# mLSTM and S5 woven into one stage with four PSUM banks each, S5's table of turns moved into the input projection

## The diff under test

`mlstm` and `s5` no longer open stages of their own. Each returns five generators, one per engine, which yield numbers; `weave` emits the instructions of both in the order of these numbers into one program per engine. mLSTM has banks 0 to 3 and S5 banks 4 to 7, with waits where a bank is used again. Buffers are placed anew so that both fit. The table `turn`, with the steps ahead of it, is made at the end of `s5_parameters`, in the input projection, whose loop now takes two steps of it per group from `v_end` on. In mLSTM the Exp and Ln of the gates stand ahead of the Silu, and the absolute value of the gates between the two halves of the convolution. The state recurrence stands ahead of the product of scores. GpSimd issues the Toeplitz copies, which SyncE did before.

```diff
 # s5_parameters, at its end
+    for n, stored in enumerate(sem["space"]):
+        dve.wait_ge(stored, 16 * (2 * TT // 4))
+    w, w2 = (p_("w_re"), p_("w_im")), (p_("re"), p_("im"))
+    cmul(*w, p_("cos"), p_("s_full"), p_("cos"), p_("s_full"), p_("u"), p_("v"))
...
+    for n in (1, 2, 4, 8, 16, 32, 64):
+        more = min(n, C - 1 - n)
...
+        tt(re, u_t, v_t, ALU.subtract)
+        if n >= 16:
+            yield
...
+        tt(im, u_t, v_t, ALU.add)
+        yield
 # in_projection, vector
                     if g == 9 or g > 16:
                         next(parameters, None)
+                    if g >= v_end:
+                        next(parameters, None)
 # mlstm: programs become generators (the number is the place in the woven order)
+    def scalar(act):
+        yield 3
+        for g in range(4):
+            act.wait_ge(sem["kv"], g + 1)
...
+        yield 9
+        act.wait_ge(sem["gate"], 1)
+        act.activation(tmp[:, 0, :], tmp[:, 0, :], ACT.Exp, scale=-1.0).then_inc(sem["act"], 1)
+        act.wait_ge(sem["act"], 1)
+        act.activation(tmp[:, 1, :], tmp[:, 0, :], ACT.Ln, bias=1.0).then_inc(sem["act"], 1)
+        yield 13
+        for j in range(HP):
+            act.wait_ge(sem["conv"], 4 * (j + 1))
+            act.activation(cT[:, j, :], cT[:, j, :], ACT.Silu, bias=V("conv_b", j)).then_inc(sem["silu"], 1)
...
+        yield 40
+        act.wait_ge(k.toeplitz, 16 * S5_L)
 # s5
-            def _(sp):
-                sp.wait_ge(sem["km"], 4)
-                sp.wait_ge(sem["zero"], 1)
-                for s in range(S5_L):
-                    sp.dma_start(T[rows, :, s * S5_C:], Km[:, :, 0:(S5_L - s) * S5_C]).then_inc(sem["toep"], 16)
+    def gpsimd(pool):
...
+        yield 26
+        pool.wait_ge(sem["km"], 4)
+        pool.wait_ge(sem["zero"], 2)
+        for s in range(S5_L):
+            pool.dma_start(T[rows, :, s * S5_C:], Km[:, :, 0:(S5_L - s) * S5_C]).then_inc(sem["toep"], 16)
+def weave(*programs):
+    marks = {p: next(p) for p in programs}
+    while marks:
+        p = min(marks, key=marks.get)
+        mark = next(p, None)
+        if mark is None:
+            del marks[p]
+        else:
+            marks[p] = mark
+
+def mlstm_and_s5(k):
+    with k.stage() as st:
+        bank = [st.psum(f"mixer_bank{i}", [P, HALF]) for i in range(8)]
+        s5_sync, s5_gpsimd, s5_scalar, s5_vector, s5_tensor = s5(k, st, bank[4:8])
+        m_sync, m_gpsimd, m_scalar, m_vector, m_tensor = mlstm(k, st, bank[0:4])
+        with st.block() as block:
+            @block.sync
+            def _(sp):
+                weave(m_sync(sp), s5_sync(sp))
...
-                mlstm(k)
-                s5(k)
+                mlstm_and_s5(k)
```

More of the change, by code:

```diff
@@ L658, in mlstm @@
     Q4 = NC // 4
-    with k.stage() as st:
[L662 to L697, removed]
@@ new lines, in mlstm @@
+    ring = k.ring
+    cT, mqT, mkT = (ring[:, n * 2048:(n + 1) * 2048].rearrange("p (j t) -> p j t", j=HP) for n in range(3))
+    interB = k.spare[0][:, 2048:4096].rearrange("p (j t) -> p j t", j=HP)
+    cmB = ring[:, 6144:8192].rearrange("p (c l) -> p c l", l=L)
+    kw = k.spare[0][:, 0:2048].rearrange("p (c l) -> p c l", l=L)
+    v1, state, upd = (ring[:, 8192 + n * 2080:8192 + (n + 1) * 2080].rearrange("p (c e) -> p c e", e=DH + 1) for n in range(3))
+    wts = st.sbuf("mlstm_weights", [P, HP, 3, P])
@@ new lines, in mlstm @@
+    gi = st.sbuf("gi", [HC, L])
+    gf = st.sbuf("gf", [HC, L])
+    tmp = st.sbuf("gate_tmp", [HC, 2, L])
+    cum = st.sbuf("cum", [HC, L])
+    rel = st.sbuf("rel", [HC, L])
+    cmax = st.sbuf("cmax", [HC, L])
+    zero = st.sbuf("zero", [HC, L])
+    gm = st.sbuf("gm", [HC, 8])
+    inter = st.sbuf("inter", [HC, L])
+    dup = st.sbuf("dup", [HC, 4, 2, L])
+    row = st.sbuf("row", [M_H, 4, NC + 1])
+    col = st.sbuf("col", [P, 4, HP, NC])
+    hn = upd
+    sq = kw
+    stat = st.sbuf("h_stat", [P, 4, HP * NC])
@@ new lines, in mlstm @@
+    dram = {n: k.nc.dram_tensor(n, sh, F32, kind="Internal").ap() for n, sh in (
+        ("gate_dram", [2 * M_H, S]), ("gm_dram", [2, HC]), ("m_dram", [2, HC]), ("cmax_dram", [M_H, S]),
+        ("inter_dram", [M_H, S]))}
+    sem = {n: st.sem("m_" + n) for n in (
+        "weights_in gates_out gates_in gm_out gm_in m_out m_in cm_out inter_out cm_in inter_in pad bias "
+        "act gate pool conv silu qk qk_act kv kv_act kv_dve cols cols_dve s_done ew qi u_done u_evac states "
+        "o_done o_evac h_done hT_done y den").split()}
@@ new lines, in mlstm, with V, sync @@
+    k.inputs_used = sem["kv"], sem["conv"]
+    vec = k.vec
+    def V(name, j):
+        a = VECS[name][0] + j
+        return vec[:, a:a + 1]
+    def sync(sp):
+        yield 0
+        sp.dma_start(wts[:, :, :, :], k.w["mlstm_w"]).then_inc(sem["weights_in"], 16)
+        yield 2
+        sp.wait_ge(sem["bias"], 1)
+        sp.dma_start(dram["gate_dram"], k.gateT[:, :]).then_inc(sem["gates_out"], 16)
+        sp.wait_ge(sem["gates_out"], 16)
+        gd = dram["gate_dram"]
+        sp.dma_start(gi[:, :], gd[0:M_H, :].rearrange("h (c l) -> (h c) l", l=L)).then_inc(sem["gates_in"], 16)
+        sp.dma_start(gf[:, :], gd[M_H:, :].rearrange("h (c l) -> (h c) l", l=L)).then_inc(sem["gates_in"], 16)
+        yield 14
+        sp.wait_ge(sem["gate"], 6)
+        for i in range(2):
+            sp.dma_start(dram["gm_dram"][i:i + 1, :].rearrange("a n -> n a"), gm[:, i:i + 1]).then_inc(sem["gm_out"], 16)
+        sp.wait_ge(sem["gm_out"], 32)
+        for i in range(2):
+            sp.dma_start(row[:, i, 0:NC], dram["gm_dram"][i, :].rearrange("(h c) -> h c", c=NC)).then_inc(sem["gm_in"], 16)
+        sp.wait_ge(sem["gate"], 7)
+        for i in range(2):
+            sp.dma_start(dram["m_dram"][i, :].rearrange("(h c) -> h c", c=NC), row[:, 2, i:i + NC]).then_inc(sem["m_out"], 16)
+        sp.wait_ge(sem["m_out"], 32)
+        for i in range(2):
+            sp.dma_start(gm[:, 2 + i:3 + i], dram["m_dram"][i:i + 1, :].rearrange("a n -> n a")).then_inc(sem["m_in"], 16)
+        yield 29
+        sp.wait_ge(sem["gate"], 8)
+        sp.dma_start(dram["cmax_dram"].rearrange("h (c l) -> (h c) l", l=L), cmax[:, :]).then_inc(sem["cm_out"], 16)
+        sp.wait_ge(sem["cm_out"], 16)
+        for q in range(2):
+            sp.dma_start(cmB[q * DH:(q + 1) * DH, :, :].rearrange("p (j c) l -> p j (c l)", j=HP),
+                         bcast_rows(dram["cmax_dram"], q, HP)).then_inc(sem["cm_in"], 16)
+        sp.wait_ge(sem["act"], 4)
+        sp.dma_start(dram["inter_dram"].rearrange("h (c l) -> (h c) l", l=L), inter[:, :]).then_inc(sem["inter_out"], 16)
+        sp.wait_ge(sem["inter_out"], 16)
+        for q in range(2):
+            sp.dma_start(interB[q * DH:(q + 1) * DH, :, :], bcast_rows(dram["inter_dram"], q, HP)).then_inc(sem["inter_in"], 16)
@@ new lines, in gpsimd @@
+    def gpsimd(pool):
+        yield 0
+        pool.memset(zero[:, :], 0.0).then_inc(sem["pad"], 1)
+        pool.memset(v1[:, :, DH:DH + 1], 1.0).then_inc(sem["pad"], 1)
+        pool.memset(state[:, :, :], 0.0).then_inc(sem["pad"], 1)
+        pool.memset(row[:, 2, 0:1], 0.0).then_inc(sem["pad"], 1)
+        yield 39
+        pool.wait_ge(sem["ew"], 1)
+        for q in range(2):
+            part = cmB[q * DH:(q + 1) * DH, :, :]
+            pool.affine_select(out=part, in_=part, compare_op=ALU.is_ge, fill=NEG, base=0,
+                               pattern=[[0, HP * NC], [1, L]], channel_multiplier=-1).then_inc(sem["pool"], 1)
@@ new lines, in scalar @@
+    def scalar(act):
+        yield 3
+        for g in range(4):
+            act.wait_ge(sem["kv"], g + 1)
+            act.activation(v1[:, 8 * g:8 * g + 8, 0:DH], bank[g][:, :].rearrange("p (c e) -> p c e", e=DH),
+                           ACT.Copy).then_inc(sem["kv_act"], 1)
+        yield 9
[7 more added lines that the diff above has]
+            act.activation(cT[:, j, :], cT[:, j, :], ACT.Silu, bias=V("conv_b", j)).then_inc(sem["silu"], 1)
+        yield 24
+        for g in range(8):
+            dst = (mqT, mkT)[g // 4]
+            act.wait_ge(sem["qk"], g + 1)
+            act.activation(dst[:, (g // 2) % 2, (g % 2) * HALF:(g % 2 + 1) * HALF], bank[g % 4][:, :], ACT.Copy,
+                           scale=(DH ** -0.5, 1.0)[g // 4]).then_inc(sem["qk_act"], 1)
+        yield 30
+        act.wait_ge(sem["gate"], 9)
+        act.activation(dup[:, 1, 0, :], rel[:, :], ACT.Exp, bias=gm[:, 4:5]).then_inc(sem["act"], 1)
+        act.activation(inter[:, :], cmax[:, :], ACT.Exp, scale=-1.0, bias=gm[:, 2:3]).then_inc(sem["act"], 1)
+        act.activation(dup[:, 2, 0, :], tmp[:, 0, :], ACT.Exp, scale=-1.0).then_inc(sem["act"], 1)
+        act.activation(dup[:, 3, 0, :], zero[:, :], ACT.Exp, bias=gm[:, 5:6]).then_inc(sem["act"], 1)
+        yield 40
+        act.wait_ge(k.toeplitz, 16 * S5_L)
+        for g in range(8):
+            act.wait_ge(sem["u_done"], g + 1)
+            act.activation(upd[:, 4 * g:4 * g + 4, :], bank[g % 4][:, 0:4 * (DH + 1)].rearrange(
```

(150 more changed lines are left out.)

787 lines of the change are left out of this document (405 added, 382 removed).

## The program it belongs to

```python
def mlstm_mixer(u, o_pre, i_pre, f_pre, conv_w, conv_b, wq, wk, wv, gate_bias, norm_gain, skip):
    c = jax.nn.silu(causal_depthwise_conv(u, conv_w, conv_b))
    q, k = (heads of c) @ wq * Dh ** -0.5, (heads of c) @ wk
    v = (heads of u) @ wv
    log_i = i_pre + gb[:H];  log_f = jax.nn.log_sigmoid(f_pre + gb[H:])
    h = mlstm_chunkwise(q, k, v, log_i, log_f)
    h = h * lax.rsqrt(jnp.mean(h * h, axis=-1, keepdims=True) + RMS_EPS)
    return jax.nn.sigmoid(o_pre) * (h * norm_gain + skip * c)

def s5_mixer(u, a_re, a_im, log_dt, b_re, b_im, c_re, c_im, d_skip, w_glu, b_glu):
    # state[t] = exp(a * dt) * state[t-1] + b_bar * u[t], complex, 16 groups of 64 states
    _, _, st_re, st_im = lax.associative_scan(combine, (a_seq_re, a_seq_im, bu_re, bu_im), axis=1)
    y = einsum(st_re, c_re) - einsum(st_im, c_im) + d_skip * uf
    z = jax.nn.gelu(y.reshape(B, S, W))
    return z * jax.nn.sigmoid(z @ w_glu + b_glu)
```

## Where the time went without the edit

| | before |
|---|---|
| time, median of 3 | 1794.27 us (1791.77 to 1796.63) |
| profiled execution | 1795.7 us, span 1793.9 us |
| mean granted clock of TensorE | 0.914 |
| PE / DVE / ACT / POOL busy | 1491.8 / 1090.4 / 798.0 / 167.7 us |

### One profiled run, no edit

How to read it: one execution, slowest core, us unless ns; L and a number is a source line. 1 busy time by engine, 2 the same in 40 slices (tenths; PEclk the granted TensorE clock), 3 DMA queues, 4 the chain that set the end, 5 groups by cost and what they waited for, 6 DMA issues and landing times. The chain is left out here.

```text
span 1793.9 us, 22920 instructions
## 1 busy us (share of the span) xinstructions
PE 1491.8 (83%) x8562; PEld 1219.7 (68%) x8562; DVE 1090.4 (61%) x1708; ACT 798.0 (44%) x1242; POOL 167.7 (9%) x117
## 2 busy tenths in 40 slices
PE   4988984446899659899999984799999999999960
PEld 3888872445677338798888871687878787787850
DVE  4325331674766574362146334688898988889857
ACT  4110003213677433351135220577777777777732
POOL 0000000000000400000000000021221212122103
PEclk9999996866899779999999996799999999999985
DMA  5112001010610013051070113699999999999937
GB/s 184 48 65 77 1 11 31 19 23 0 247 48 5 4 71 117 4 185 47 1 281 13 47 47 101 229 397 398 398 400 396 400 397 400 397 398 399 396 141 293
DMA packets 137951, 319.15 MB, mean 178 GB/s; under 512 B 10600, under 2 KB 28792, under 8 KB 137472
## 3 DMA queue, kind: packets, MB, share of 16 engines
q1 hardware_dynamic: 130432, 290.81, 43.6%
q0 software_dynamic: 7440, 27.27, 4.0%
HBM read 281.62 MB, written 35.85 MB: 177 GB/s over the span
## 5 line engine op out<-in xcount | busy, mean ns | idle before, releaser
L2429 DVE TENSOR_TENSOR gate_low<-raw_gate,gate_high 128x2048 fp32r<-128x2048 f32 x64 | 143.8, 2289 | 36.5 <-ACT gate_high L2388 36.5
L2429 DVE TENSOR_TENSOR down_low<-yT,down_high 128x2048 fp32r<-128x2048 f32 x64 | 143.8, 2288 | 34.7 <-ACT down_high L2388 34.7
L2388 ACT ACTIVATE down_high<-yT 128x2048 fp32r<-128x2048 f32 x64 | 119.1, 1909 | 85.8 <-DMA yT<-in_expert_w_down 85.8
L2388 ACT ACTIVATE gate_high<-raw_gate 128x2048 fp32r<-128x2048 f32 x64 | 119.0, 1908 | 72.1 <-DMA raw_gate<-in_expert_w_gu 41.3
L2429 DVE TENSOR_TENSOR up_low<-raw_up,up_high 128x2048 fp32r<-128x2048 f32 x64 | 143.5, 2284 | 1.2 <-ACT up_high L2388 1.1
L2388 ACT ACTIVATE up_high<-raw_up 128x2048 fp32r<-128x2048 f32 x64 | 119.0, 1909 | 22.0 <-DMA raw_up<-in_expert_w_gu 22.0
L96 PE MATMUL gate_bank<-gate_high,block_high 128*128 128x512 f32 x256 | 104.1, 407 | 15.5 <-DVE block_low L2435 15.3
L96 PE MATMUL down_bank<-down_high,hidden_high 128*128 128x512 f32 x256 | 103.4, 404 | 7.8 <-DVE down_low L2429 7.8
L96 PE MATMUL up_bank<-up_high,block_high 128*128 128x512 f32 x256 | 102.9, 402 | 0.0
L1359 ACT ACTIVATE probs<-scores,attn_ends 128x128 f32<-128x128 f32 (+1 forms) x192 | 84.0, 438 | 40.5 <-DVE attn_ends L1382 40.5
L98 PE MATMUL down_bank<-down_high,hidden_low 128*128 128x512 f32 x256 | 100.9, 394 | 0.0
(11 more groups left out here) (441 smaller groups left out, 3582.2 us busy)
## 6 DMA issues: line engine op xcount, KB each, us to landing
raw_gate<-in_expert_w_gu SPq DMA_DIRECT2D x32, 2048.0 KB, 11.8
raw_up<-in_expert_w_gu SPq DMA_DIRECT2D x32, 2048.0 KB
yT<-in_expert_w_down SPq DMA_DIRECT2D x32, 2048.0 KB, 11.8
y_dram<-yT SPq DMA_DIRECT2D x32, 512.0 KB, 11.3
y_dram<-y_zero SPq DMA_DIRECT2D x1, 8192.0 KB, 34.3
mix_chunks<-in_w_in SPq DMA_DIRECT2D x3, 2048.0 KB, 7.7
mixers_ring<-v_dram SPq DMA_DIRECT2D x3, 2048.0 KB, 9.4
mix_out_weights<-in_xattn_w_kv SPq DMA_DIRECT2D x6, 1024.0 KB, 5.5
```

The source lines that it names most:

```text
L2388: act.activation(half_of(k.parts[part][0], half).bitcast(F32R), half_of(k.raw[part], half), ACT.Copy)\
L2429: dve.tensor_tensor(half_of(k.parts[part][1], half).bitcast(F32R), half_of(k.raw[part], half), half_of(k.parts[part][0], half), ALU.subtra ...
```

## Measured

New time over old: 0.957, so faster.

| | before | after |
|---|---|---|
| time, median of 4 | 1793.80 us (1791.77 to 1796.63) | 1717.79 us (1714.58 to 1718.40) |
| ratio, 95% interval | | 0.957 (0.9554 to 0.9586) |
| profiled execution's span | 1793.9 us | 1716.4 us |
| mean granted clock of TensorE | 0.914 | 0.933 |
| first DVE work of mLSTM to attention's first matmul | 186.7 us | 107.6 us |

The kernel is 76.0 us faster by the medians and 77.5 by the spans. The two stages lost 79.1 us, and the rest of the span grew by 1.6.

The account below looks back on a forecast made before the run. Two chains laid end to end, not one engine, bound the stages: 186.7 us becomes about 104 (83 of DVE work plus 20 of waits), saving about 83, less 5 given back: 1794 - 78 = 1716 us, range 1700 to 1740.

Parts of the forecast that it names:

- the 20 us that it put down for waits: Merged mLSTM and S5 stage: estimated 20 us of waits on top of DVE's 83 us of work.
- two chains laid end to end: mLSTM and S5 stages, 186.7 us: about half of each engine's time is waiting, which the other branch's work can fill.
- The other 16.4 us of the table move to the projection and hide.: S5's table of turns: 16.4 of 17.1 us of DVE hide under PE-filled query and key products.
- The logarithms ahead of the Silu shorten mLSTM's chain by some 12 us.: mLSTM's gates: putting the logarithms ahead of the Silu shortens the chain by some 12 us.
- The merged stage holds about 83 us of DVE work, with 20 us of waits on top: 103 to 105 us.: Merged stage: DVE work of 99.4 - 16.4 = 83 us plus 20 us of waits, about 103 to 105 us.
- About 92 us of PE.: Merged stage: about 92 us of PE work once the projection's last matmuls are taken off.
- I give back 5 us for later landings of the Toeplitz copies and extra table loads.: Merged stage: 5 us lost to later copies, now issued by GpSimd, and extra ScalarE table loads.
- The strongest other way: Stage keeps 187 us, table stalls PE in projection: about 1800 us; chances 0.02 within 0.3%, 0.02 slower by over 0.3%.

## Looking back

### Why the prediction was right, and where its terms were off

The prediction said 1716 us, and 1717.8 us was measured. Part of that closeness is luck: two of its terms were off and cancelled, and no row gave the 20 us that it put down for waits.

**The main cause.** The prediction read the two stages as two chains laid end to end, each waiting about half of its time, and expected the woven stage to put one branch's work into the other's waits. That is what happened: between mLSTM's first DVE work and attention, DVE's idle time fell from 88.0 to 18.6 us and the stretch from 186.7 to 107.6 us. With the same instructions, buffers and banks, but S5 run through before the main part of mLSTM, the stage took 139.2 us and the kernel 1752.3: the interleaving of the main bodies is worth 31.6 us. The 47.5 us between 186.7 and 139.2 belong to the table, the logarithms, the common start, in which S5's transposes and kernel products run under mLSTM's convolution, and one barrier less. Alone in the kernel before, the table moved shortened the stages by 14.0 us and the logarithms by 10.3. If those add, 23.2 us are left for the common start, the barrier and two smaller moves, of the state recurrence and of the Toeplitz copies' issue; that these add was not tried, and none of these was put back alone. The traces show where 22.4 us of it sit, in waits that the run with S5 first no longer has: 8.3 us of DVE from mLSTM's last product to S5's first copy, 6.1 us from S5's last DVE step to attention, 2.0 us at S5's kernel products, and 6.1 us of the 15.2 ahead of S5's GLU, because its output products took 7.0 us and not 11.96, and the transposes behind them 2.0 and not 3.7.

**"The other 16.4 us of the table move to the projection and hide."** Right. DVE's busy time ahead of the stage rose by 15.0 us (16.4 is what the steps spanned, with the gaps between them), PE's busy share there is unchanged (63.9 of 64.6 us in both kernels, from 195 us on) and the stage starts at the same time (260.5 and 260.6 us). With the 13.0 us of the table proper made in the woven stage again, the stage grew by 12.3 us and the kernel took 1725.4 us, 7.6 more. In the kernel before, moved alone, it gave 14.0 of the 16.4: DVE then waited 1.2 us for S5's input products, which the table had covered, and S5 began 1.2 us later.

**"The logarithms ahead of the Silu shorten mLSTM's chain by some 12 us."** Right for the chain: done alone in the kernel before, the gate step came 13.5 us sooner in the stage and the stages were 10.3 us shorter. In the woven kernel, the logarithms behind the two Silus cost 3.4 us of stage length, and 1.3 us by the medians, which is inside their spread.

**"The merged stage holds about 83 us of DVE work, with 20 us of waits on top: 103 to 105 us."** The waits came out at 18.6 us of the 107.6. The work was the term that was mis-sized: 89.1 us. No work was added. Of the 6.1 us, 5.6 are DVE instructions that took longer while GpSimd worked: two S5 products took 2.60 and 2.59 us, against 0.68 beside them, while GpSimd made mLSTM's causal mask, and the gate bias took 4.26 us, not 2.47, beside two of its memsets and not one. With the mask started earlier, under DVE products that read PSUM, the kernel took 1715.9 us: only one S5 product was slow and DVE's work was 87.0 us, but the stage shortened by 0.9 us only, as waits grew. With S5 run through before the mask, all of its products took 0.69 us. The stage came out at 107.6 us where the sum had 104.

**"About 92 us of PE."** Off: 78.1 us for the same 1236 matmuls. The largest part is S5's 64 output products behind the scan: they took 11.96 us before, at a granted clock of 0.50, and 6.69 after, at 1.00. After, PE comes to them from other work; before, from waits of 21.1 and 3.3 us. That the waits alone made the difference is not shown: with S5 run through first the same products ran at 1.00, in 7.0 us, behind waits of 8.7 and 1.8 us. PE did not bind the stage, where DVE had 89.1 us of work. The row of PE before, and stretches with these products in the kernel before and then after:

```profile
405.53 11.96 PE L1229 MATMUL sb<-yT,chunk_states 64*128 64x128 f32 x64 [3.28 <-DVE yT L1156]
```

```profile
405.50:417.40 11.90, 11.87 (x64) 11.67 (x64) 3.84 (x7) 1.79 (x3) 0.00 (x0) 0.50 0.00 0
```

```profile
315.20:322.00 6.80, 6.80 (x72) 6.68 (x72) 6.73 (x14) 5.37 (x8) 0.45 (x1) 1.00 0.01 2
```

**"I give back 5 us for later landings of the Toeplitz copies and extra table loads."** This step failed: neither was there. S5's output products waited for no copy (they started at 307.5 us, right behind mLSTM's products), and the stage has eight table loads where the two stages had nine. The 5 us kept in reserve here covered the 3.6 us by which the stage was longer than forecast and the 1.6 us that the rest of the span grew. Without this wrong term the sum would have been 1711 us.

**The strongest other way**, that the fixed orders interlock and the table holds up the projection, did not come about: the longest wait of DVE in the stage is 2.1 us.

### What to carry to other kernels

Where a stage's engines are each half idle and the waits are a chain's, look for an independent chain next to it. Estimate the woven stage by the busiest engine's work plus its waits, not by the longer chain: here that gave 103 to 105 us for 107.6, where the 20 us of waits were a guess that came out near 18.6. Once the stage is filled, work moved off that engine is worth nearly its full length in it (12.3 us of stage for 13.0 of DVE). In that sum, ask which engines of the two branches will newly run at the same time, since VectorE instructions that were free of GpSimd in the old order may not be in the new one.

### What the runs showed of the hardware

**VectorE held by GpSimd.** A 128x512 product with both inputs in SBUF took 0.68 us, and 2.60 when it started during GpSimd's 64x2048 select (two of them in 4.86 us); in the version with the mask started earlier, the products with one input in PSUM ran at 0.62 us each under the same select. The Trainium skill, SBUF — State Buffer, "Who interferes with whom", says that a VectorE instruction with two SBUF inputs contends with a GpSimd instruction that reads SBUF and that one with at most one SBUF input, outside certain modes, does not; by its section "Summary: rules for kernel authors" the second one to start is blocked until the first ends. The rows agree: each of the two selects held one product, and the second product ended at 316.2 us, 0.5 us behind the second select.

The gate bias was slow beside GpSimd's memsets. In the kernel after, two memsets of 1.8 us run from 260.7 to 264.3 us and the bias takes 4.26 us, to 264.9; in the kernel before, one memset of 1.82 us, to 262.5, and the bias takes 2.47, to 263.0; in the kernel before with the table moved, GpSimd issued a DMA first, the memsets began only at 261.55 us, and the bias, started at 260.03, took 0.74:

```profile
260.70 1.83 POOL L777 MEMSET mixers_ring<- 128x2080 f32 x1
...
262.51 1.80 POOL L1101 MEMSET mix_out_weights<- 128x2048 f32 x1
```

```profile
260.63 1.82 POOL L740 MEMSET mix_out_weights<- 128x2080 f32 x1
```

```profile
260.03 0.74 DVE L833 TENSOR_SCALAR gateT<-gateT,vec 8x1024 f32<-8x1024 f32 x1 [0.94 <-PEq L2764]
```

The first fence is the timeline of POOL in the kernel after, the second that in the kernel before, the third that of DVE in the kernel before with the table moved. In that last kernel three steps of the convolution with both inputs in SBUF ran beside the memset of 1.85 us and were not held: 3.93 us, and 3.92 with no memset near. The 3.5 us between 0.74 and 4.26 stand at the head of mLSTM's chain, since the gates go to DRAM behind the bias. A version of the woven kernel with the memsets placed later was not tried, so what they cost the stage is not shown.

**TensorE's clock after a wait.** The same 64 products ran at a granted clock of 0.50, the 1.2 GHz level, after PE had waited 21.1 us and then 3.3 us for DVE, and at 1.00, the 2.4 GHz level, when they followed other matmuls. The length of the waits does not settle it. With the table moved in the kernel before, they ran at 0.50, in 11.96 us, behind waits of 7.1 and 2.4 us with 6.1 us of products between; with S5 run through first in the woven kernel, at 1.00, in 7.0 us, behind waits of 8.7 and 1.8 us with 5.4 us between. What decides between these two is not shown. The Trainium skill, TensorE: Matmul & The Clock Gate, "What's actually happening", describes these two levels as that of an idle and that of a busy engine. In the kernels before and after the rows agree: the lower level stands behind waits, the higher one behind work.
